# Seven merge slots of the state-space loop in three rounded passes

## What was changed

The merge slots of steps 1 to 7 of the state-space loop (the last seven of the twelve) become split products in three passes. ScalarE splits off the rounded high part of the normalized input once, before step 1; VectorE subtracts in three pieces. For each slot ScalarE writes the high halves of the weights into the tensor of the pick matrices, and VectorE subtracts them in the ring, in place.

```diff
+        with nc.sbuf_tensor("slot_rows_low", [P, 2, T], F32R) as slot_rows_low:
+            pass
...
+        MERGES = [g for g, (what, _) in enumerate(SLOTS) if what == "u"][-7:]
+
+        def merge_ring_half(n, m, of=ring):
+
+            return of[:, MERGES[n] % RING, :].rearrange("p (k n) -> p k n", k=KT)[:, :, m * P:(m + 1) * P]
+
+        def merge_high_half(m):
+
+            return pick[:, m, :].rearrange("p (k n) -> p k n", k=KT)
...
-            spare = [lambda: linear("u", to_act, h, T)] * 12
+            def split_merge():
+
+                n = merged[0]
...
+                for m in range(2):
+                    pe.wait_ge(sem("merge_low"), 2 * n + m + 1)
+                    w = merge_high_half(m), merge_ring_half(n, m, of=ring_low)
+                    ps = to_act.fill(pe)
+                    for k in range(KT):
+                        for i, (a_, b_) in enumerate(PASSES):
+                            ins = pe.matmul(ps[:, 0:T], w[a_][:, k, :], merge_h_part(b_, k), start=k == 0 and i == 0,
+                                            stop=k == KT - 1 and i == 2)
+                    close(to_act, ins)
+                free_slot(to_act.ready, to_act.n)
+
+            spare = [lambda: linear("u", to_act, h, T)] * 5 + [split_merge] * 7
...
                 if step < S_H:
                     s_rows(step + 1)
+                    if step == 1:
+                        pe.wait_ge(sem("merge_h_low"), 3)
                     spare.pop(0)()
                 s_values(step)
...
+            def merge_high(n):
+
+                g = MERGES[n]
+                act.wait_ge(landed[g % RING], 16 * (g // RING + 1))
+                for m in range(2):
+                    act.activation(merge_high_half(m), merge_ring_half(n, m), ACT.Identity)\
+                        .then_inc(sem("merge_high"), 1)
+
             s_exps(0)
+            act.wait_ge(sem("dve_tile_ready"), marks["s_products"])
+            act.activation(merge_h_high, hh[:, :, T:TC], ACT.Identity).then_inc(sem("merge_h_high"), 1)
             for step in range(S_H + 1):
                 if step < S_H:
                     s_exps(step + 1)
                     for _ in range(2 if step == 0 else 1):
                         spare.pop(0)()
+                if step < S_H - 1:
+                    merge_high(step)
...
+            def merge_low(n):
+
+                for m in range(2):
+                    dve.wait_ge(sem("merge_high"), 2 * n + m + 1)
+                    dve.tensor_tensor(merge_ring_half(n, m, of=ring_low), merge_ring_half(n, m),
+                                      merge_high_half(m).bitcast(F32), sub).then_inc(sem("merge_low"), 1)
+
+            dve.wait_ge(sem("merge_h_high"), 1)
+            for low, at in ((merge_h_low, slice(0, 4)), (merge_h_low_next, slice(4, 6)), (slot_rows_low[:, :, :], slice(6, 8))):
+                tt(low, hh[:, at, T:TC], merge_h_high[:, at, :].bitcast(F32), sub, done=sem("merge_h_low"))
             for step in range(S_H + 1):
                 s_weights(step)
...
                 if step < S_H:
                     s_least(step + 1)
+                if step < S_H - 1:
+                    merge_low(step)
```

More of the change, by code:

```diff
@@ L572, in build @@
         merged_low = [room(4, T, of=work_rounded)]
+        again(16928)
+        merge_h_high = room(KT, T, of=work_rounded)
+        again(13856)
+        merge_h_low = room(4, T, of=work_rounded)
+        again(3072)
+        merge_h_low_next = room(2, T, of=work_rounded)
+        again(upper + 4 * T)
         again(upper + 8 * T)
@@ L682, in in_halves_of, with merge_h_part @@
             return in_high_half(n, b), in_ring_half(n, b, of=ring_low)
+        MERGES = [g for g, (what, _) in enumerate(SLOTS) if what == "u"][-7:]
[3 more added lines that the diff above has]
+            return pick[:, m, :].rearrange("p (k n) -> p k n", k=KT)
+        def merge_h_part(o, k):
+            if not o:
+                return merge_h_high[:, k, :]
+            return merge_h_low[:, k, :] if k < 4 else merge_h_low_next[:, k - 4, :] if k < 6 else slot_rows_low[:, k - 6, :]
         block = ctx.enter_context(nc.Block())
@@ L1530, in _ @@
             pe.wait_ge(sem("a_rotated"), 8)
-            spare = [lambda: linear("u", to_act, h, T)] * 12
+            merged = [0]
+            def split_merge():
+                n = merged[0]
+                assert slot[0] == MERGES[n]
+                merged[0] += 1
+                slot[0] += 1
+                for m in range(2):
[9 more added lines that the diff above has]
+            spare = [lambda: linear("u", to_act, h, T)] * 5 + [split_merge] * 7
             def a_scores(n):
@@ L1643, in _ @@
             s_products(1)
+            marks["s_products"] = to_dve.n
             s_rows(0)
```

## The computation

```python
u = jnp.split(h @ w_in[l], split_pts, axis=-1)            # u[10]: merge gates
...
y_s, y_sc = ssd_mixer(u[7], u[8], u[9], ...)              # eight heads, two directions
...
def gated_merge(y_m, y_a, y_s, gate_pre, w_m, w_a, w_s, w_o):
    g_m, g_a, g_s = jnp.split(jax.nn.sigmoid(gate_pre), N_BRANCH, axis=-1)
    return (g_m * (y_m @ w_m) + g_a * (y_a @ w_a) + g_s * (y_s @ w_s)) @ w_o
```

## Baseline

| | us |
|---|---|
| median of 3 runs | 1629.31 |
| the profiled execution | 1629.92 |
| its span | 1627.9 |
| TensorE matmul busy | 1565.2 (96%) |
| VectorE busy | 1033.9 (64%) |
| ScalarE busy | 650.7 (40%) |

### One profiled run, no edit

One profiled execution on the slowest core, in us unless ns is written; L12 is line 12 of the kernel. 1 busy time (PEld: TensorE's weight loads), 2 busy tenths in 40 slices (PEclk: granted clock), 3 DMA queues, 4 the chain that ended last, 5 costly groups with the idle time before them and its releaser, 6 DMA issues.

```text
span 1627.9 us, 23954 instructions
## 1 busy us (share of the span) xinstructions
PE 1565.2 (96%) x9663; PEld 1220.4 (75%) x9663; DVE 1033.9 (64%) x1603; ACT 650.7 (40%) x927; POOL 0.2 (0%) x4
## 2 busy tenths in 40 slices
PE   6999899999999998999999999999999999999998
PEld 3788656766787875567667868977647788989998
DVE  3667744423795377544237969449857664699886
ACT  3445332322573343223225763424234442354443
POOL 0000000000000000000000000000000000000000
PEclk9999999999999999999999999999999999999999
DMA  9977798888998597987888973325713333645540
GB/s 351 307 232 244 281 347 332 321 336 326 364 339 289 183 352 280 359 335 300 343 323 363 343 256 104 109 79 202 250 60 91 104 117 125 211 154 183 182 156 27
DMA packets 188245, 393.12 MB, mean 241 GB/s; under 512 B 11365, under 2 KB 102232, under 8 KB 174824
## 3 DMA queue, kind: packets, MB, share of 16 engines
q1 hardware_dynamic: 186462, 390.21, 66.9%
q10 hardware_dynamic: 1674, 1.38, 0.3%
HBM read 390.52 MB, written 1.05 MB: 241 GB/s over the span
## 4 chain that ended last, share of the span: by engine, by line
PE 82%; DMA 7%; DVE 6%; ACT 3%; issue 1%; ACTq 0%; SPq 0%; DVEq 0%
PE bank L718 10%; PE bank L1143 8%; PE bank L1705 8%; PE bank L1170 4%; PE bank L1206 4%; PE bank L1448 4%; PE bank L745 4%; PE bank L1156 4%; PE bank L1716 4%; DMA ring<-in_moe_w_up_dram 3%; PE bank L1239 3%; PE bank L762 3%; PE bank L1224 2%; PE bank L923 2%; PE bank L864 2%; PE bank L778 2%
## 5 line engine op out<-in xcount | busy, mean ns | idle before, releaser
L2717 DVE TENSOR_TENSOR parts<-ring,parts 128x2048 fp32r<-128x2048 f32 x84 | 191.7, 2291 | 169.5 <-ACT parts L2015 169.0
L1803 ACT ACTIVATE work<-bank 128x256 f32<-128x256 f32 (+3 forms) x228 | 99.4, 448 | 366.8 <-PE bank L718 58.1
L2015 ACT ACTIVATE parts<-ring 128x2048 fp32r<-128x2048 f32 x84 | 160.4, 1920 | 154.1 <-DMA ring<-in_moe_w_up_dram 49.5
L718 PE MATMUL bank<-hh,ring 128*128 128x256 f32 x640 | 141.5, 380 | 2.3 <-ACT work L1803 1.8
L718 PEld LDWEIGHTS bank<-hh,ring 128*128 128x128 f32 x640 | 120.6, 190 | 21.4 <-issue 5.8
L1143 PE MATMUL bank<-parts 128*128 128x512 f32 x576 | 132.5, 391 | 0.0
L1705 PE MATMUL bank<-parts 128*128 128x256 f32 x1056 | 128.6, 284 | 2.2 <-DVE parts L3346 2.2
L1705 PEld LDWEIGHTS bank<-parts 128*128 128x128 f32 x1056 | 127.6, 192 | 3.0 <-issue 3.0
L1143 PEld LDWEIGHTS bank<-parts 128*128 128x128 f32 x576 | 107.7, 188 | 27.2 <-issue 4.9
L1170 PE MATMUL bank<-ring,work 128*64 128x512 f32 x512 | 113.4, 595 | 5.6 <-DMA ring<-in_moe_w_up_dram 5.6
L3301 DVE TENSOR_TENSOR parts<-ring,parts 128x2048 fp32r<-128x2048 f32 x37 | 84.8, 2292 | 14.2 <-ACT parts L2328 13.6
(11 more groups left out here) (386 smaller groups left out, 2672.9 us busy)
## 6 DMA issues: line engine op xcount, KB each, us to landing
ring<-in_moe_w_gate_dram SPq DMA_DIRECT2D x64, 1024.0 KB, 9.4
ring<-in_moe_w_up_dram SPq DMA_DIRECT2D x64, 1024.0 KB, 6.0
ring<-in_moe_w_down_dram SPq DMA_DIRECT2D x64, 1024.0 KB, 9.1
ring<-in_ada_w_dram SPq DMA_DIRECT2D x48, 1024.0 KB, 8.7
ring<-in_w_in_dram SPq DMA_DIRECT2D x32, 1024.0 KB, 5.9
ring<-in_w_mod_dram SPq DMA_DIRECT2D x24, 1024.0 KB, 7.3
ring<-in_w_up_dram SPq DMA_DIRECT2D x22, 1024.0 KB, 5.1
ring<-in_gla_w_in_dram SPq DMA_DIRECT2D x12, 1024.0 KB, 8.8
```

The costliest lines, as they stand in the source:

```text
L718: ins = pe.matmul(ps[:, 0:n], w[:, k, m * P:(m + 1) * P], rhs(k), start=k == 0, stop=k == kt - 1)
L1803: act.activation(dst, view, func, **kw).then_inc(tiles.taken, 1)
L2015: act.activation(moe_w[:, i % 3, 0, :], ring[:, g % RING, :], ACT.Identity)\
L2717: dve.tensor_tensor(moe_w[:, i % 3, 1, :], ring[:, (MOE_AT[layer] + AT[n, kind, half, 0]) % RING, :], moe_w[:, i % 3, 0, :].bitcast(F32), ...
```

## Forecast, written ahead of the run

TensorE paced the loop before; a ring through VectorE and ScalarE would pace it after. About 19 us in six rounds, about 6 us ahead and a little drain lose about 26 us: 1655 us, 8 times in 10 between 1643 and 1664.

## On the chip

The edit cost 1.4% of the run time.

The changed kernel takes 1652.03 us (median of 4 runs, 1648.41 to 1656.43), beside 1628.65 us for the kernel before (median of 4). The ratio is 1.0135 with a 95% interval of 1.0116 to 1.0154: slower by about 23 us. The profiled execution of the changed kernel took 1656.43 us with a span of 1654.6 us; it is the longest of the four, so sums over its trace come out above the median.

What follows compares the result with a forecast made beforehand.

Steps and rivals of the forecast that it cites:

- a ring of waits: State-space loop: VectorE and ScalarE order closes a ring, about 12.4 us a round instead of TensorE's 9.24 us step.
- The gain on TensorE: Seven merge slots: three rounded passes replace plain products, a slot falling from 7.07 to about 5.85 us, 8.6 us in all.
- The rounds: Six rounds between the seven slots: 11.7 or 13.2 us, some 12.4 with handovers, instead of 9.24; about 19 us lost.
- The delay before the first rounded slot: Ahead of the rounds: splitting the activations and the first high and low delay the first rounded slot by about 6 us.
- The drain after the last slot: End of the state-space loop: the drain of the last step adds a little.
- The 26 us: Whole predicted loss: the six rounds, the delay before the first rounded slot and the drain, about 26 us.
- the branches behind it: After the loop: branches follow without a gap on TensorE, so the loss of about 26 us stays.
- The strongest way to the other side: In the loop: high and low hide under TensorE, 8.6 us come through, 1621 us; faster by over 0.2%: chance 0.06.

## Afterwards

### Why the prediction was right, and where its sizes were off

It forecast 1655 us and a slowdown; 1652.03 us were measured. Its main step was that the change turns a stage paced by TensorE into one paced by a ring of waits: VectorE's low part, weights, output and minima, ScalarE's exponentials, tanh and high part, and back to the low part. That ring is the main cause of the outcome: each round of it took 11.4 or 12.8 us, where a step had taken 9.24 us. With ScalarE's tanh and high parts put ahead of the exponentials and nothing else changed, the kernel took 1633.72 us, a ratio to the kernel before of 1.0014 (0.9995 to 1.0033) instead of 1.0135. The six rounds between the seven slots fell from 71.33 to 54.45 us. With only the output moved out of the ring, every round became 10.9 us instead of 11.4 or 12.8 us and the kernel took 1645.19 us.

The gain on TensorE: forecast 1.22 us a slot from the records of both kinds of matmul. With the rounded passes kept and the splitting of the weights left out, a step took 7.98 us against 9.24 us, so 1.26 us, and the kernel 1624.11 us. This gain is real, but in the changed kernel the slots from the second on are off the chain, and the gain does not arrive. The Trainium skill says in "FP8 and Floating Point Precision", section TensorE Precision Notes, that a true FP32 product takes four passes through the array. The trace comes near but lower: a plain product at 0.44 us is 3.6 times a rounded pass at 0.122 us, so three passes save less than a quarter.

The rounds: forecast 11.7 or 13.2 us, "some 12.4 with handovers", a loss of 19 us in six. This term was mis-sized. The rounds were 11.4 and 12.8 us, and the loss of the six was 16.0 us. The two tanh took 0.63 us together instead of about 0.8, the two low parts 2.36 us instead of 2.48. The mean of long and short rounds was too high as well, since only two of the six hold the long output: the measured mean is 11.9 us. The 12.4 us were no more than the middle of 11.7 and 13.2 us, without any handovers added.

The delay before the first rounded slot: forecast about 6 us, measured 5.7 us. VectorE's three subtractions for the activations stand ahead of the first weights, and the first high part stands behind the second batch of exponentials. The kernel without the weights' split shows the activations' share of this: about 2.4 us by its time, 2.7 us by its trace. The other 3 us are the wait for the tanh, the first high part and the first low part.

The drain after the last slot: forecast as a little, measured 2.6 us. Here a step was missing: the clock. TensorE idles 2.16 us ahead of the last values, and these eight matmul records then took 3.04 us; with idle TensorE time filled they took 1.73 us. That is 1.3 us of the drain. The first branch linear, which follows, took 7.50 us instead of 7.17 us and makes most of the last 0.4 us. The kernel with filled idle time as a whole got no faster (1657.07 us), partly because its first filler waited 6.74 us for a bank.

That the sum came out so near owes something to luck. The 26 us held 19 us for the six rounds, 3 us too many, and about 1 us for the drain, where the drain and the branches behind it took 3 us.

The strongest way to the other side was that high and low hide under TensorE, at 1621 us. By amount of work they nearly could: with the tanh and high parts put first, VectorE was busy for 48.1 of the 54.5 us of six rounds, or 8.0 us a round, as long as a step with the passes alone. Yet even there none of the 8.6 us came through, as TensorE waited 0.4 to 1.6 us for each low part and a round took 9.1 us. In the order of the change they cannot hide: ScalarE's high part of a step stands behind exponentials that wait for VectorE's minima, and these stand behind the low part of the step before. The Trainium skill says in "TensorE: Matmul & The Clock Gate", section Architectural detail, that ScalarE and VectorE run strictly first in, first out. The trace agrees: in each of the six rounds the high copy starts just behind the eight exponentials and two tanh, while ScalarE stood idle for 5.2 to 7.1 us ahead of those exponentials.

About 2.0 us of the 26.7 us between the two profiled spans lie ahead of the first row spread of the loop, where the change does nothing in the trace; the medians differ by 23.4 us.

### What to carry to other kernels

When work is moved from a busy engine to two idle ones, follow one item once round through every queue it stands in, and compare that round with the step of the busy engine; busy shares do not show it. A producer for the next step belongs ahead of the long wait in its queue, not behind it: moving the tanh and the high copies ahead of the exponentials on ScalarE was worth about 20 us here (1.0135 to 1.0014 of the kernel before). Such a move can leave a weaker ring behind: here TensorE's slot became part of it, and a round took 9.1 us where the passes alone allowed 7.98 us. When the ring can't be cut, move what is not part of it into one of its waits, as the outputs were.

### What was not expected of the hardware

TensorE's granted clock falls in the new gaps, which the kernel before does not show in this stage (1.00 in every stretch of it from 1264 to 1370 us). Two neighbouring stretches of the changed kernel (columns: us, busy time and count of PE, PEld, DVE, ACT and POOL, granted clock as a share, DMA share, GB/s):

```profile
1354.00:1358.00 4.00, 0.82 (x8) 0.53 (x4) 0.45 (x1) 4.00 (x11) 0.00 (x0) 0.86 0.66 252
1358.00:1362.00 4.00, 2.61 (x12) 2.61 (x13) 3.86 (x4) 0.96 (x2) 0.00 (x0) 0.50 0.00 0
```

TensorE was busy for 0.82 of 4 us in the first, and the second runs at 0.50 of full speed, which is the 1.2 GHz level. The slot that starts there does not lie on the chain, so most of this costs nothing: with the clock held full in four of five rounds by matmuls on constants, the five rounds still took 59.84 us, as without them. Where the matmuls do lie on it, at the drain, the last values took 3.04 us instead of 1.73 us. The first rounded slot lies on the chain as well and took 8.71 us, where the second took about 5.9 us:

```profile
1299.50 8.71 PE bank L1570 x48
```

But its round grew only to 11.49 us, beside 11.39 us for a round that likewise has only a short output or none.
